# Late products of a hybrid layer in plain fp32, with the up projection's panels stationary

## The chip, the cores and the metric

The kernel runs as one program on 8 cores of one Trainium2 chip. The time is the device time of the slowest core, in microseconds (us). Each core computes 64 of the 512 latent tokens; for the convolution it also computes one row on either side, so that its products have 66 rows. Every core reads all weights of the layer.

## What is computed

One layer. The first half (modulated RMSNorm, input projection, latent attention, bidirectional S5 scan) is not touched by the change; its results are the attention branch, the S5 readout and the gate logits. The part that matters, cut from the reference (sh2, sc2, g1 and g2 are modulation vectors):

```
def rmsnorm(x, g):
    y = x * lax.rsqrt(jnp.mean(x * x, axis=-1, keepdims=True) + EPS)
    return y * g

def modulate(h, shift, scale):
    return h * (1.0 + scale) + shift

def ssm_glu(y, w_glu):                     # w_glu 512 x 2048
    val, gate = jnp.split(jax.nn.gelu(y) @ w_glu, 2, axis=-1)
    return val * jax.nn.sigmoid(gate)

def merge_branches(a, s, gate_logits, w_out):        # w_out 1024 x 1024
    ga, gs = jnp.split(gate_logits, N_BRANCH, axis=-1)
    return (jax.nn.sigmoid(ga) * a + jax.nn.sigmoid(gs) * s) @ w_out

def conv_ffn(h, p):                        # w_up 1024 x 5632, w_down 2816 x 1024
    u = dwconv3(h @ p["w_up"], p["conv_w"], p["conv_b"])
    val, gate = jnp.split(u, 2, axis=-1)
    return (jax.nn.silu(gate) * val) @ p["w_down"]

    s_l = ssm_glu(s5_readout(u, xs_f, xs_b, p), p["w_glu"])
    x = x + g1 * merge_branches(a_l, s_l, gl, p["w_out"])
    x = x + g2 * conv_ffn(modulate(rmsnorm(x, p["norm2_g"]), sh2, sc2), p)
```

All tensors are fp32.

## The kernel before

**Panels.** The weights stream from HBM as panels of 1 MB, [128 partitions x 2048] fp32, all on one DMA queue (SyncE's, SP), in the order of a list `STREAM`: first the modulation, the input projection and attention, and last the late stages: `glu` (4 panels), `wout` (4), `up` (22) and `down` (11). A panel lands in a slot of a ring (`ring`); the table `GIVEN_BACK` and the function `positions` decide which slot. From the glu panels on, 7 late slots (`LATE`) are there too, in memory that the scan's tables gave back. SP interleaves the first of these loads with the transfers of the S5 blocks b = 0 to 3: of each block the chunk kernels are written to HBM (`kf_scratch`, L598), read back as Toeplitz tiles (`TTm`, L605), and behind them stands a panel (L565).

**Split products.** PE multiplies plain fp32 in two passes per matmul, which the profile shows as two instructions (L2053, `perm`, is 44 matmuls and 88 instructions). The late stages use fp32r parts in place of it: ACT (or DVE) rounds a panel to `own_hi` (L542, or L544 on DVE), and POOL or DVE subtracts (L550) to make `ring_lo`. The strings `HI_BY` and `LO_BY` say which engine takes which panel; `OWN_HI` lists the 8 places for upper parts, and `LEAD` = 7 how many panels ahead of the conv steps the splits run. The activations are split likewise (`yT`, `mT`, `h2T`, each with `_hi` and `_lo`). `own_product` then does three products for each k: x_hi with w_hi, x_hi with w_lo, x_lo with w_hi (`three`, all recorded at L1699). The activations are stationary (66 or 67 columns loaded), and the weights move, 256 or 512 columns at a time. A panel of up holds 8 k-tiles of 256 columns, 128 of the value and 128 of the gate.

**The late stages, in order.** After the scan's last block (b = 3, on DVE: `W`, `tmpA`, `tmpB` of 128x768 and two scans, L1543), PE makes the S5 outputs (L1925, L1929), DVE turns them, ACT applies GELU, and glu starts. DVE multiplies each glu panel's result with the sigmoid of its gate and merges it with the attention branch (`s_sb`); `turn_merged` transposes it, wout follows. For each wout panel DVE makes a quarter of the new x (`wout_t`, `x1`), ACT sums its squares (`junk2`, L1102), and PE turns the quarter (`turn_x1`, L2034); DVE multiplies with the gain (`h2T`, `gained`). The norm's scale is not in `h2T`: it is applied afterwards to the rows of the up product by ACT (`up_rows`, `Usb`, L1120), where a 67th row carries the shift. `gate_rows(1)` (L1998) spreads the gate g2 over rows; POOL's `gdiag` (L829) feeds it.

**Up and conv.** For each up panel f: 24 products (66 + 1 rows), ACT scales and copies them out of PSUM (`Usb`), `turn_up` brings them back to channels on partitions with two products with `perm` (L2053), ACT does the convolution's centre tap (`cv`, L1129), DVE the other taps (L1172), ACT the SiLU, DVE the product and its two parts `actT` (L1662, L1164). After that the splits of panel f + 7 stand on DVE (`split_ahead`).

**Down.** `down_product` keeps the activations stationary and moves the panel's parts 512 columns at a time (L2076 to L2079), eight products a panel. The end adds the residual and writes out.

Of the kernel before, what the change touches and what calls it, by code (L numbers as in the profile page):

```python
# [81 lines left out]
def positions():  # L82
# [6 lines left out]
    for n, stage in enumerate(STREAM):  # L89
        n_of.setdefault(stage, []).append(n)  # L90
        slots = [SMALL] if stage == "kr" else list(range(RING if n < N_CQ else RING - 1 if n < N_MID else RING_MID)) + (list(LATE_SLOTS) if n >= N_LATE else [])
# [34 lines left out]
OWN_SPLIT = ("glu", "wout", "up", "down")  # L126
OWN_SPLIT_PANELS = [n for n, stage in enumerate(STREAM) if stage in OWN_SPLIT]
OWN_SPLIT_RANK = {n: i for i, n in enumerate(OWN_SPLIT_PANELS)}
OWN_HI = ((122, "u_group", 3 * NB, 0), (130, "u_group", 3 * NB, 0), (113, "y_mm", 2, 0), (97, "v_mm", 3, 0), (40, "y_mm", 4, 0),
          (189.375, "y_mm", 4, 0), (173.25, "gelu_done", 6, 8), (83.625, "merged_ready", 4, 11))  # L130


def upper_places():

    place, before, last = [], [], {}
    for s in range(len(OWN_SPLIT_PANELS)):
        i = min((i for i, p in enumerate(OWN_HI) if p[3] <= s), key=lambda i: last.get(i, -1))
        place.append(i)
        before.append(last.get(i))
        last[i] = s  # L140
    return place, before


OWN_HI_PLACE, OWN_HI_BEFORE = upper_places()
# [101 lines left out]
def build(nc, a, out):  # L246
    ctx = ExitStack()
    with ctx:
# [65 lines left out]
        yT_hi, yT_lo = at("yT_hi", 76.25, [P, NB, ROWS], F32R), at("yT_lo", 75, [P, NB, ROWS], F32R)  # L314
        mT_hi, mT_lo = at("mT_hi", 61, [P, KD, ROWS], F32R), at("mT_lo", 67.25, [P, KD, ROWS], F32R)

        h2T = at("h2T", 75, [P, KD, ROWS + 1])
        h2T_hi, h2T_lo = at("h2T_hi", 79.25, [P, KD, ROWS + 1], F32R), at("h2T_lo", 81.5, [P, KD, ROWS + 1], F32R)
# [1851 lines left out]
```

## Time and profile before

| what | us |
|---|---|
| runs | 556.94, 555.43, 556.63; median 556.63 |
| profiled execution, slowest core (core 7): first to last instruction | 555.4 |
| the other cores' spans | 547.2 to 554.2 |
| PE busy | 370.0 (67%) |
| DVE busy | 474.9 (86%) |
| POOL busy | 378.0 (68%) |
| ACT busy | 219.6 (40%) |

The profiled execution has no time of its own beside its span; the span is 1.2 us under the median of the runs. How to read the views: a row of the timeline is a start, a duration, an engine, a line and an operation with its output, its inputs and their shapes; successive like operations are joined (x3), and the bracket gives the idle time before and what ended it. PE is the matmul, PEld the load of its stationary operand. PEclk in a row of windows is the granted clock of TensorE in that stretch: 1.00 is 2.4 GHz, 0.50 is 1.2 GHz, and a value between them is a stretch with both.

### The profile page before, as it was taken

How to read it: one execution, taken by the hardware profiler on the slowest of the kernel's cores; microseconds unless marked ns; L12 is line 12 of the kernel's file. 1: busy time of each engine (PE TensorE's matmuls, PEld its weight loads, DVE VectorE, ACT ScalarE, POOL GpSimd, SP SyncE). 2: the span in 40 equal slices, each digit the busy share in tenths (PEclk: the TensorE clock that was granted, in tenths of full speed). 3: DMA queues.
4: the chain of work that ended last, by engine and by line, in shares of the span. 5: the costliest groups of instructions: out<-in, count | busy, mean ns of one | idle time of the engine just before them, and what ended most of it. 6: DMA issues, size and time to landing. Idle time of an engine off the chain costs nothing.

```text
span 555.4 us, 7392 instructions; the slowest of 8 cores (547.2 to 555.4 us)
## 1 busy us (share of the span) xinstructions
PE 370.0 (67%) x2673; PEld 291.4 (52%) x2673; DVE 474.9 (86%) x754; ACT 219.6 (40%) x387; POOL 378.0 (68%) x370
## 2 busy tenths in 40 slices
PE   2178387996599508788604972828567867677984
PEld 0043386884476206457503850616567867666842
DVE  6484999989899996684999999795889889899996
ACT  2663225310342002447401733533347354545670
POOL 0496999999999998998996047385753727263431
PEclk9779698999699858999955998868778969697989
DMA  7997850798618704630101465764327629094630
GB/s 223 278 348 248 253 207 1 257 335 249 228 9 294 299 4 157 196 141 11 40 0 26 139 187 170 258 273 159 149 83 293 238 99 334 29 333 171 188 126 19
DMA packets 22229, 97.89 MB, mean 176 GB/s; under 512 B 3600, under 2 KB 8560, under 8 KB 12082
## 3 DMA queue, kind: packets, MB, share of 16 engines
q1 hardware_dynamic: 21250, 95.73, 51.4%
q10 hardware_dynamic: 944, 1.70, 0.8%
q8 instruction: 21, 0.34, 0.3%
q14 instruction: 14, 0.11, 0.1%
HBM read 95.09 MB, written 2.33 MB: 175 GB/s over the span
## 4 chain that ended last, share of the span: by engine, by line
DVE 37%; PE 13%; issue 6%; ACT 3%; DMA 1%; ACTq 0%; DVEq 0%
DVE ring_lo L550 5%; PE ps L1699 5%; DVE cv L1172 3%; DVE W L1548 3%; DVE actT L1164 3%; DVE actT L1662 3%; DVE s_sb L1164 3%; DVE W L1164 3%; DVE cv L1164 3%; DVE h2T_lo L1164 2%; DVE tmpA L1164 1%; ACT own_hi L542 1%; DMA ring<-in_panels 1%; PE ps L1925 1%; DVE tmpB L1164 1%
## 5 line engine op out<-in xcount | busy, mean ns | idle before, releaser
L550 POOL TENSOR_TENSOR ring_lo<-ring,own_hi 128x2048 fp32r<-128x2048 f32 x23 | 113.4, 4953 | 92.5 <-ACT own_hi L542 54.3
L542 ACT ACTIVATE own_hi<-ring 128x2048 fp32r<-128x2048 f32 x37 | 70.1, 1904 | 6.6 <-DMA ring<-in_panels 6.6
L1699 PE MATMUL ps<-own_hi,h2T_hi 128*67 128x256 f32 x176 | 54.3, 308 | 1.4 <-DVE h2T_lo L1164 1.4
L550 DVE TENSOR_TENSOR ring_lo<-ring,own_hi 128x2048 fp32r<-128x2048 f32 x18 | 53.2, 2964 | 0.1
L1699 PE MATMUL ps<-ring_lo,h2T_hi 128*67 128x256 f32 x176 | 53.2, 302 | 0.0
L1699 PE MATMUL ps<-own_hi,h2T_lo 128*67 128x256 f32 x176 | 52.8, 300 | 0.0
L1269 DVE SCALAR_TENSOR_TENSOR ring<-ring,c_row 128x1024 f32<-128x1024 f32 x32 | 43.0, 1358 | 3.5 <-DMA ring<-in_panels 2.9
L702 POOL TENSOR_TENSOR E<-E,zp 128x256 f32<-128x256 f32 (+5 forms) x56 | 40.0, 714 | 4.4
L1699 PE MATMUL ps<-ring,hoT 128*66 128x256 f32 (+1 forms) x160 | 35.9, 382 | 5.9 <-DMA ring<-in_panels 5.9
L1699 PE MATMUL ps<-ring,cs 128*2 128x256 f32 x80 | 22.5, 446 | 24.5 <-DMA ring<-in_panels 24.4
L1925 PE MATMUL ps<-CP,SBD 128*10 128x128 f32 x256 | 11.9, 346 | 38.3 <-DVE SBD L1164 38.3
L1129 ACT ACTIVATE cv<-ps,VEC 128x64 f32<-128x64 f32 x44 | 15.2, 398 | 45.9 <-DVE actT L1164 45.9
L2053 PE MATMUL ps<-perm,Usb 67*128 67x66 f32 x88 | 14.7, 296 | 28.1 <-DVE cv L1172 28.1
L1699 PEld LDWEIGHTS ps<-ring,hoT 128*66 128x66 f32 x160 | 22.7, 144 | 18.5 <-issue 8.3
L702 POOL TENSOR_TENSOR pt<-E,zp 128x256 f32<-128x256 f32 (+5 forms) x56 | 32.3, 576 | 0.0
L1172 DVE SCALAR_TENSOR_TENSOR cv<-ps,VEC,cv 128x64 f32<-128x64 f32 x88 | 22.8, 281 | 8.9 <-ACT cv L1129 7.3
L1925 PEld LDWEIGHTS ps<-CP,SBD 128*10 128x10 f32 x256 | 8.1, 114 | 41.1 <-DVE SBD L1164 39.6
L2053 PEld LDWEIGHTS ps<-perm,Usb 67*128 67x128 f32 x88 | 13.4, 217 | 29.4 <-ACT Usb L1120 22.4
L1699 PEld LDWEIGHTS ps<-own_hi,h2T_hi 128*67 128x67 f32 x176 | 27.3, 155 | 1.8 <-DVE h2T_lo L1164 1.8
L1699 PEld LDWEIGHTS ps<-ring,cs 128*2 128x2 f32 x80 | 7.4, 95 | 38.7 <-issue 16.9
L1699 PEld LDWEIGHTS ps<-ring_lo,h2T_hi 128*67 128x67 f32 x176 | 27.2, 154 | 0.0
L1699 PEld LDWEIGHTS ps<-own_hi,h2T_lo 128*67 128x67 f32 x176 | 27.0, 153 | 0.0
(311 smaller groups left out, 1240.7 us busy)
## 6 DMA issues: line engine op xcount, KB each, us to landing
ring<-in_panels SPq DMA_DIRECT2D x79, 1024.0 KB, 7.2
xall<-in_x SPq DMA_DIRECT2D x1, 2048.0 KB, 15.1
TTm<-kf_scratch SPq DMA_DIRECT2D x32, 64.0 KB, 2.3
u_scratch<-ust ACTq DMA_DIRECT2D x6, 256.0 KB, 9.0
ring<-in_panels SPq DMA_DIRECT2D x2, 768.0 KB, 10.9
ustage<-u_scratch SPq DMA_DIRECT2D x8, 192.0 KB, 4.3
ring<-in_panels SPq DMA_DIRECT2D x2, 576.0 KB, 9.3
xall<-in_ctx SPq DMA_DIRECT2D x1, 1024.0 KB, 20.6
```

The costliest lines, as they stand in the source:

```text
L542: eng.activation(own_hi[OWN_HI_PLACE[s]][:, :], ring[SLOT[n]][:, :], ACT.Copy).then_inc(hi_made["A"], 1)
L550: eng.tensor_tensor(ring_lo[SLOT[n]][:, :], ring[SLOT[n]][:, :], own_hi[OWN_HI_PLACE[s]][:, :].bitcast(F32), ALU.subtract).then_inc(lo_mad ...
L702: ch(pool.tensor_tensor(o_, x_.to_broadcast(shape), y_.to_broadcast(shape), ALU.mult))
L1129: act.activation(cv[f % 2][:, v, :], bank[2 + f % 2][:, ROWS * v + 1:ROWS * v + 1 + OWN], ACT.Identity, scale=VEC[:, V_W1 + col:V_W1 + col ...
L1164: return V_.tensor_tensor(o_, x_, y_, op)
L1172: return V_.scalar_tensor_tensor(out=o_, in0=x_, scalar=s, in1=y_, op0=op0, op1=op1)
L1269: ins = V_.scalar_tensor_tensor(out=w[:, i, :] if last else vjunk[:, :], in0=w[:, i, :], scalar=1.0, in1=c_[:, :], op0=ALU.mult, op1=ALU.m ...
L1548: ch(V_.tensor_tensor_scan(w, r8[:, 16 * d + m:16 * d + m + 1].to_broadcast([P, NK]), w, 0.0, ALU.mult, ALU.add))
L1662: ch.step(V_.tensor_copy(actT[:, f, 0:OWN], cv[f % 2][:, 0, :]))
L1699: ins = pe.matmul(out_, w_, x_, start=(first and i == 0), stop=(last and i == len(wx) - 1))
L1925: pe.matmul(bank[Y_BANK[b]][32 * m:32 * m + WIN, P * g2:P * g2 + P], SBD[r][:, d, m, g2, :], CP_[b][:, r, d, m, GC * (1 - d):GC * (1 - d) ...
L2053: ins = pe.matmul(bank[2 + f % 2][:, ROWS * v:ROWS * v + ROWS], Usb[f % 3][:, P * v:P * v + P], perm[:, :], start=True, stop=True)
```

## The change

- The panels of glu, wout and up are no longer split. Their products are plain fp32, straight from the ring (`yT` and `mT` in place of their parts).
- In up the panel is stationary, 128x128 at a time, and the tokens move (66 columns): `up_product`. The result already has channels on partitions, so `Usb`, `up_rows` and `turn_up` go.
- The norm's scale is put on the rows of x (`x1n`), eight products with `perm` turn them, DVE multiplies with the gain and adds `shiftT`, which POOL makes from the shift and a mask (`col_mask`, one more small DMA).
- Only down is still split, all by ACT (`down_upper`) and DVE (`down_lower`): 5 panels during the up loop (`SPLIT_AT`), the other 6 after it. POOL has no split left.
- 10 late slots in place of 7, used in a fixed turn with ring slots 0 and 2 (`LATE_TURN`). SP issues three panels behind block b = 2 in place of one, and another ahead of the tiles of b = 3.

The core of the diff:

```diff
+LATE_TURN = list(LATE_SLOTS)[:9] + [0, 2] + list(LATE_SLOTS)[9:]
-HI_BY = "AAAA" + "AAAA" + ("AAAAD" * KF)[:KF] + "A" * (KF // 2)
-LO_BY = "PPPD" + "PPPD" + "PPPPD" + ("PDPDP" * KF)[:KF - 5] + ("DDP" * KF)[:KF // 2]
-LEAD = 7
+DOWN_HI = ((105, "yown_ready", 2), (173.25, "gelu_done", 6), (83.625, "merged_ready", 4), (40, "y_mm", 4), (189.375, "y_mm", 4))
+AHEAD = len(DOWN_HI)
+SPLIT_AT = (12, 14, 16, 18, 20)
...
                 if b == NB - 1:
-                    load(N_LATE + 2)
+                    load(N_LATE + 4)
...
-                if b in (1, 2):
-                    load(N_LATE + b - 1)
-            for n in range(N_LATE + 3, len(STREAM)):
+                if b == 1:
+                    load(N_LATE)
+                if b == 2:
+                    for i in range(1, 4):
+                        load(N_LATE + i)
+            for n in range(N_LATE + 5, len(STREAM)):
                 load(n)
...
             gate_diag(0)
-            for s in range(len(LO_BY)):
-                if s == WOUT_S:
-                    pool.wait_ge(grow_mm, 1)
-                    gate_diag(1)
-                if LO_BY[s] == "P":
-                    own_lower(pool, s)
+            pool.wait_ge(mask_in, 16)
+            sh = [P, KD, ROWS]
+            pool.tensor_tensor(shiftT[:, :, :], modb[:, 24:32, 0, None].to_broadcast(sh), col_mask[:, None, :].to_broadcast(sh),
+                               ALU.mult).then_inc(shiftT_ready, 1)
+            pool.wait_ge(grow_mm, 1)
+            gate_diag(1)
...
-            tt(row_scale[0:ROWS, :], own_st[:, 14:15], row_mask[0:ROWS, :], ALU.mult).then_inc(scale_ready, 1)
-            own_upper(V_, UP_S + 4)
-            own_lower(V_, UP_S + 4)
-            own_lower(V_, UP_S + 6)
+            ch.step(tt(row_scale[:, :], own_st[:, 14:15], row_mask[:, :], ALU.mult))
+            for j in range(2):
+                half = slice(512 * j, 512 * j + 512)
+                ts(x1n[:, half], x1[:, half], row_scale[:, 0:1]).then_inc(x1n_ready, 1)
+            V_.wait_ge(shiftT_ready, 1)
+            for j in range(2):
+                k = slice(4 * j, 4 * j + 4)
+                V_.wait_ge(x1_T, j + 1)
+                ch.step(tt(h2T[:, k, :], bank[j][:, 0:4 * ROWS].rearrange("p (k t) -> p k t", k=4),
+                           gain2[:, k, None].to_broadcast([P, 4, ROWS]), ALU.mult))
+                tt(h2T[:, k, :], h2T[:, k, :], shiftT[:, k, :], ALU.add).then_inc(h2_ready, 1)
...
-            def turn_up(f):
-
-                pe.wait_ge(up_read, f + 1)
-                if f < 2:
-                    pe.wait_ge(grow_ready, 2)
+            for j in range(2):
+                pe.wait_ge(x1n_ready, j + 1)
+                for k in range(4):
+                    ins = pe.matmul(bank[j][:, ROWS * k:ROWS * k + ROWS], x1n[:, P * (4 * j + k):P * (4 * j + k) + P], perm[0:ROWS, :],
+                                    start=True, stop=True)
+                ins.then_inc(x1_T, 1)
+
+
+            def up_product(f):
+                n = N_OF["up"][f]
+                loaded(pe, n)
                 if f >= 2:
                     pe.wait_ge(cv_D, 2 * (f - 2) + 2)
+                w = ring[SLOT[n]][:, :].rearrange("p (k v n) -> p k v n", k=KD, v=2)
                 for v in range(2):
-                    ins = pe.matmul(bank[2 + f % 2][:, ROWS * v:ROWS * v + ROWS], Usb[f % 3][:, P * v:P * v + P], perm[:, :], start=True, stop=True)
-                ins.then_inc(up_T, 1)
+                    for k in range(KD):
+                        if f == 0 and v == 0 and k % 4 == 0:
+                            pe.wait_ge(h2_ready, k // 4 + 1)
+                        ins = pe.matmul(own_bank("up", f)[:, ROWS * v:ROWS * v + ROWS], w[:, k, v, :], h2T[:, k, :],
+                                        start=k == 0, stop=k == KD - 1)
+                ins.then_inc(own_done, 1)
```

How the order of instructions moves, at three places. A row is line, operation, output<-inputs and shape of the output; a count at its end joins like instructions, and a plain fp32 matmul is one row entry here but two instructions in the profile.

PE, from wout's last panel to the first of up, before (`own_hi_*` and `ring_lo_*` are a panel's parts, `ident,x` the turns of x, `gdiag` the gate rows):

```order
L1699 MATMUL ps<-own_hi_233,mT_hi 66x256
L1699 MATMUL ps<-ring_lo_65,mT_hi 66x256
L1699 MATMUL ps<-own_hi_233,mT_lo 66x256
L2034 MATMUL ps<-ident,x_106 128x66 x2
L1998 MATMUL ps<-gdiag,ones 66x128 x8
L2034 MATMUL ps<-ident,x_106 128x66 x2
L1699 MATMUL ps<-own_hi_238,h2T_hi 67x256
L1699 MATMUL ps<-ring_lo_76,h2T_hi 67x256
L1699 MATMUL ps<-own_hi_238,h2T_lo 67x256
```

The same place in the change:

```order
L1619 MATMUL ps<-ring_61,mT 66x256 x8
L1619 MATMUL ps<-ring_62,mT 66x256 x8
L1619 MATMUL ps<-ring_63,mT 66x256 x8
L1904 MATMUL ps<-gdiag,ones 66x128 x8
L1944 MATMUL ps<-perm,x1n 128x66 x8
L1959 MATMUL ps<-h2T,ring_64 128x66 x16
L1959 MATMUL ps<-h2T,ring_49 128x66 x16
```

The turns of x no longer stand between wout panels; all eight stand behind the gate rows, and each up panel is 16 matmuls of 66 columns.

SP, the queue of the S5 tiles and the first late panels, before:

```order
L605 DMA TTm_213<-kf_scratch 16x8x128 x8
L565 DMA ring_57<-in_panels 128x2048
L598 DMA kf_scratch<-Kf 128x240
L565 DMA ring_58<-in_panels 128x2048
L605 DMA TTm_214<-kf_scratch 16x8x128 x8
L565 DMA ring_59<-in_panels 128x2048
```

In the change:

```order
L584 DMA TTm_217<-kf_scratch 16x8x128 x8
L543 DMA ring_57<-in_panels 128x2048
L543 DMA ring_58<-in_panels 128x2048
L543 DMA ring_59<-in_panels 128x2048
L577 DMA kf_scratch<-Kf 128x240
L543 DMA ring_60<-in_panels 128x2048
L584 DMA TTm_218<-kf_scratch 16x8x128 x8
L543 DMA ring_61<-in_panels 128x2048
```

Two more panels stand ahead of the last block's `kf_scratch` and `TTm`.

DVE, the end of the program, before (the last conv products and the splits of down):

```order
L1164 TENSOR_TENSOR cv_244<-cv_244,sl_246 128x64
L1662 CAST actT<-cv_244 128x64
L1164 TENSOR_TENSOR actT<-cv_244,actT 128x64
L550 TENSOR_TENSOR ring_lo_70<-ring_56,own_hi_236 128x2048
L1164 TENSOR_TENSOR cv_245<-cv_245,sl_247 128x64
L1662 CAST actT<-cv_245 128x64
L1164 TENSOR_TENSOR actT<-cv_245,actT 128x64
L550 TENSOR_TENSOR ring_lo_71<-ring_57,own_hi_237 128x2048
L550 TENSOR_TENSOR ring_lo_73<-ring_59,own_hi_233 128x2048
L550 TENSOR_TENSOR ring_lo_74<-ring_60,own_hi_238 128x2048
L1164 TENSOR_TENSOR ost<-ps,fold 64x512 x2
```

In the change:

```order
L1116 TENSOR_TENSOR cv_243<-cv_243,sl_245 128x64
L1589 CAST actT<-cv_243 128x64
L1116 TENSOR_TENSOR actT<-cv_243,actT 128x64
L528 TENSOR_TENSOR ring_lo_82<-ring_65,down_hi_236 128x2048
L528 TENSOR_TENSOR ring_lo_73<-ring_56,down_hi_237 128x2048
L528 TENSOR_TENSOR ring_lo_74<-ring_57,down_hi_238 128x2048
L528 TENSOR_TENSOR ring_lo_75<-ring_58,down_hi_239 128x2048
L528 TENSOR_TENSOR ring_lo_76<-ring_59,down_hi_240 128x2048
L528 TENSOR_TENSOR ring_lo_77<-ring_60,down_hi_236 128x2048
L1116 TENSOR_TENSOR ost<-ps,fold 64x512 x2
```

Six lower parts now stand in a row behind the last conv product, where three did.

## Rows read from the trace of the kernel before

**Rows 1.** The page, part 4: the chain that ended last, by line

```profile
DVE ring_lo L550 5%; PE ps L1699 5%; DVE cv L1172 3%; DVE W L1548 3%; DVE actT L1164 3%; DVE actT L1662 3%; DVE s_sb L1164 3%; DVE W L1164 3%; DVE cv L1164 3%; DVE h2T_lo L1164 2%; DVE tmpA L1164 1%; ACT own_hi L542 1%; DMA ring<-in_panels 1%; PE ps L1925 1%; DVE tmpB L1164 1%
```

**Rows 2.** The page, part 5: splits of POOL and ACT (busy, mean ns of one)

```profile
L550 POOL TENSOR_TENSOR ring_lo<-ring,own_hi 128x2048 fp32r<-128x2048 f32 x23 | 113.4, 4953 | 92.5 <-ACT own_hi L542 54.3
L542 ACT ACTIVATE own_hi<-ring 128x2048 fp32r<-128x2048 f32 x37 | 70.1, 1904 | 6.6 <-DMA ring<-in_panels 6.6
```

**Rows 3.** Timeline of DVE, the scan of block 2 and of block 3

```profile
316.63 0.92 DVE L1164 TENSOR_TENSOR W<-W,tmpA 128x768 f32<-128x768 f32 x1
...
321.89 1.72 DVE L1164 TENSOR_TENSOR tmpA<-W,E 128x40 f32<-128x40 f32 x1
...
330.19 3.56 DVE L1164 TENSOR_TENSOR W<-W,tmpA 128x768 f32<-128x768 f32 x1
...
338.98 7.60 DVE L1543 TENSOR_TENSOR_SCAN W<-decay,W 128x768 f32<-128x768 f32 x2
346.61 0.20 DVE L1164 TENSOR_TENSOR tmpA<-W,E 128x40 f32<-128x40 f32 x1
```

**Rows 4.** Timeline of POOL beside it

```profile
321.59 1.96 POOL L829 TENSOR_TENSOR gdiag<-ident,modb 128x1024 f32<-128x1024 f32 x1 [20.94 <-issue]
328.40 14.91 POOL L550 TENSOR_TENSOR ring_lo<-ring,own_hi 128x2048 fp32r<-128x2048 f32 x3 [4.85 <-ACT own_hi L542]
```

**Rows 5.** Windows: busy us (count) of PE, PEld, DVE, ACT, POOL; PEclk, DMA share, GB/s

```profile
337.40:348.60 11.20, 0.00 (x0) 0.00 (x0) 11.00 (x15) 3.19 (x2) 5.91 (x2) 0.72 0.26 107
348.60:352.90 4.30, 4.19 (x81) 3.07 (x81) 2.53 (x6) 1.12 (x4) 0.00 (x0) 0.54 0.50 168
...
401.30:405.70 4.40, 0.04 (x1) 0.00 (x0) 4.33 (x3) 0.00 (x1) 4.08 (x1) 0.78 0.91 344
405.70:409.50 3.80, 3.78 (x19) 3.78 (x20) 2.30 (x6) 3.11 (x7) 1.21 (x1) 0.50 0.02 4
409.50:521.20 111.70, 82.20 (x614) 80.61 (x612) 101.81 (x161) 60.97 (x104) 50.25 (x12) 0.84 0.53 192
...
444.70:449.70 5.00, 0.00 (x0) 0.00 (x0) 4.10 (x6) 1.90 (x5) 2.92 (x1) 0.50 0.36 147
449.70:455.00 5.30, 5.20 (x25) 5.23 (x26) 4.26 (x12) 2.98 (x8) 0.00 (x0) 0.50 0.01 3
455.00:463.00 8.00, 8.00 (x72) 8.00 (x71) 7.59 (x21) 7.02 (x13) 1.25 (x1) 1.00 0.70 253
...
549.50:555.40 5.90, 0.00 (x0) 0.00 (x0) 2.50 (x4) 0.55 (x1) 0.00 (x0) 0.88 0.17 44
```

**Rows 6.** Timeline of PE: plain fp32 panels with x stationary; a batch of outputs

```profile
223.65 3.64 PE L1699 MATMUL ps<-ring,hoT 128*66 128x256 f32 x16 [1.38 <-DMA ring<-in_panels]
...
330.31 7.08 PE L1699 MATMUL ps<-ring,oT 128*66 128x512 f32 x16 [2.43 <-DVE yturn L1500]
```

**Rows 7.** Timeline of PEld: 67x128 stationary operands of turn_up, at 0.50 and at 1.00

```profile
449.77 0.93 PEld L2053 LDWEIGHTS ps<-perm,Usb 67*128 67x128 f32 x4 [7.93 <-ACT Usb L1120]
450.57 0.23 PEld L1699 LDWEIGHTS ps<-own_hi,h2T_hi 128*67 128x67 f32 x1
...
455.34 0.53 PEld L2053 LDWEIGHTS ps<-perm,Usb 67*128 67x128 f32 x4
455.79 0.14 PEld L1699 LDWEIGHTS ps<-own_hi,h2T_hi 128*67 128x67 f32 x1
```

**Rows 8.** Timeline of DVE: a quarter of x, and the norm's tail

```profile
407.11 0.42 DVE L1164 TENSOR_TENSOR x<-x,wout_t 66x256 f32<-66x256 f32 x1
...
413.78 0.15 DVE L1639 TENSOR_REDUCE own_st<-own_st 66x1 f32<-66x4 f32 x1
...
416.04 0.15 DVE L1164 TENSOR_TENSOR row_scale<-own_st,row_mask 66x1 f32<-66x1 f32 x1
```

**Rows 9.** Timeline of DVE: a lower part with POOL idle

```profile
519.73 2.28 DVE L550 TENSOR_TENSOR ring_lo<-ring,own_hi 128x2048 fp32r<-128x2048 f32 x1
```

**Rows 10.** Timeline of SP: the queue around block 3

```profile
328.24 3.63 SPq L605 DMA_DIRECT2D TTm<-kf_scratch  x8
```

More of the change, by code:

```diff
@@ L90, in positions @@
         n_of.setdefault(stage, []).append(n)
[L91 removed]
+        slots = [SMALL] if stage == "kr" else list(range(RING if n < N_CQ else RING - 1 if n < N_MID else RING_MID))
         if n >= STREAM.index("wo"):
@@ L99, in release @@
             if i not in last:
-                return back.index(("late", i - LATE_SLOTS.start)) if i in LATE_SLOTS else -1
+                return -1
             stage = STREAM[last[i]]
             return back.index((stage, n_of[stage].index(last[i])))
-        s = min(slots, key=release)
+        s = LATE_TURN[(n - N_LATE) % len(LATE_TURN)] if n >= N_LATE else min(slots, key=release)
         slot.append(s)
@@ L121 @@
 SPLIT_RANK = {n: i for i, n in enumerate(SPLIT_PANELS)}
[L126 to L144, printed above, removed]
-HI_BY = "AAAA" + "AAAA" + ("AAAAD" * KF)[:KF] + "A" * (KF // 2)
-LO_BY = "PPPD" + "PPPD" + "PPPPD" + ("PDPDP" * KF)[:KF - 5] + ("DDP" * KF)[:KF // 2]
-LEAD = 7
-GLU_S, WOUT_S, UP_S, DOWN_S = 0, 4, 8, 8 + KF
+DOWN = N_OF["down"]
+N_DOWN = len(DOWN)
+DOWN_HI = ((105, "yown_ready", 2), (173.25, "gelu_done", 6), (83.625, "merged_ready", 4), (40, "y_mm", 4), (189.375, "y_mm", 4))
+AHEAD = len(DOWN_HI)
+SPLIT_AT = (12, 14, 16, 18, 20)
 def last_of(slot, n_end):
@@ L313, in build @@
         yT = at("yT", 78, [P, NB, ROWS])
[L314 to L318, printed above, removed]
+        mT = at("mT", 61, [P, KD, ROWS])
+        x1n = at("x1n", 67.25, [ROWS, D])
+        shiftT = at("shiftT", 71.25, [P, KD, ROWS])
+        col_mask = at("col_mask", 206.625, [P, ROWS])
+        h2T = at("h2T", 75, [P, KD, ROWS])
         gates = at("gates", 79.25, [ROWS, 2 * D])
@@ L1069, in own_gelu @@
                 act.activation(y[:, :, OWN + 1:ROWS], y_[:, :, n + 1, 0:1], ACT.Gelu_apprx_tanh).then_inc(gelu_done, 1)
-                act.wait_ge(gelu_done, 3 * part + 3)
-                act.activation(yT_hi[:, blocks, :], y, ACT.Copy).then_inc(y_hi, 1)
-            for p in range(2, 4):
-                own_upper(act, GLU_S + p)
             own_gelu(0, slice(0, NB - 1))
@@ L2059, in _ @@
-            for f in range(1, KF):
-                own_product("up", f, (h2T_hi, h2T_lo), KD, rows=ROWS + 1)
-                turn_up(f - 1)
+                    for k in range(KD):
[4 more added lines that the diff above has]
+                ins.then_inc(own_done, 1)
@@ L2063, in down_product @@
+            for f in range(KF):
+                up_product(f)
             def down_product(p):
-                w_hi, w_lo = own_parts(N_OF["down"][p], 2)
+                n = DOWN[p]
+                pe.wait_ge(down_lo_ready, p + 1)
+                w_hi, w_lo = (b_[:, :].rearrange("p (k n) -> p k n", k=2) for b_ in (down_hi[p % AHEAD], ring_lo[SLOT[n]]))
                 pe.wait_ge(act_ready, 2 * p + 2)
@@ L2083, in down_product @@
                         ins.then_inc(own_done, 1)
-            down_product(0)
-            turn_up(KF - 1)
-            for p in range(1, KF // 2):
+            for p in range(KF // 2):
                 down_product(p)
```

215 lines of the change are left out of this document (68 added, 147 removed).

## Prediction

> **What bounds the kernel now.** I read the chain of waits first. Its largest line is the lower parts, `ring_lo`, then the DVE lines of scan, merge and conv around it [rows 1]: the late stages are held by DVE, and DVE partly by the splits. The groups of instructions say why: POOL's 23 lower parts take 4.95 us each, where DVE alone takes 2.28 [rows 2, 9]. The timeline of DVE shows what they do to their neighbour. From the first `W` step to the first small `tmpA` step, block 2 of the scan takes 321.89 - 316.63 = 5.26 us, block 3 the same work in 346.61 - 330.19 = 16.42 [rows 3]; the difference is that POOL's three lower parts run from 328.40 on [rows 4]. One scan pair takes 7.60 us there. So DVE stands still beside a long POOL instruction. Even POOL's `gdiag` at 321.59 makes a 40-column step of DVE 1.72 us long, against 0.20 [rows 3, 4].
>
> Last I read windows by stage, with the granted clock [rows 5]. What the reader is to see is that the clock follows PE's gaps. Where PE is idle (337.4 to 348.6, 401.3 to 405.7, 444.7 to 449.7) it falls to 0.50, and PE then works on at 0.50 though it is busy all the time (3.78 of 3.80 us from 405.7, 5.20 of 5.30 from 449.7), until a run of wide products has lifted it to 1.00. Up takes 111.7 us for 22 panels, 5.1 each, with PE busy for 82.2 and DVE for 101.8: up is a DVE stage now.
>
> **The change, part by part**, against the span of 555.4.
>
> 1. *Scan and outputs.* POOL's lower parts go, so block 3 costs what block 2 cost: 16.42 - 5.26 = 11.2 us less. POOL's new `shiftT` (528 columns, beside 1.96 us for gdiag's 1024: 1.0) stands beside block 2's end and may hold DVE as gdiag did: +1.0 (bounds 0 and 1.0), net -10.2. PE then has no 11-us gap ahead of the last outputs, so these run at 1.00: 4.3 us x 0.54 = 2.3, -2.0. Glu starts at 354.6 - 12.2 = 342.4. Its panels have to be there by then; three are queued ahead, see the second rival.
>
> 2. *Glu and wout.* Plain fp32 costs PE more and the others nothing. A glu panel is 8 passes of 512 columns: 7.08 / 2 = 3.54 us; a wout panel is 16 of 256: 3.64 [rows 6]. Glu 14.2, the turn of the first half 0.5, wout 14.6, and 1.9 for what hides under nothing: the last glu panel's merge, partly beside half a wout panel, and the second turn with its copy. DVE's four short steps a panel (0.42 each, as [rows 8]) fit under 3.5. Wout ends at 342.4 + 31.2 = 373.6; before it ended at 401.3 [rows 5], where DVE and POOL waited on each other. Gain 27.7 so far.
>
> 3. *Tail between wout and up.* Before, 8.2 us (401.3 to 409.5). Now x must have its scale before anything is turned: 0.84 for the last quarter of x (two steps of 0.42), some 0.5 for its square and sum on ACT (the like step of DVE is 0.42), 2.4 for the norm's small steps (413.78 to 416.19) [rows 8], some 0.5 for the first half of `x1n`, then 16 passes with `perm` at 0.20 = 3.2 [rows 7]; `h2T`'s first half is made beside the second turn. 7.4, with a handoff 7.5 us, so up starts at 381.1, against 409.5. PE is idle for over 2 us of it and lightly used for the rest.
>
> 4. *Up, the disputed term.* A panel is 16 matmuls of two passes, so the stage has 22 x 32 = 704 passes, each with a load of a new 128-column stationary operand for 66 moving columns. The nearest rows are `turn_up`'s: 128 stationary columns, 66 moving, fp32. From the first load to the load behind the four, it takes 450.57 - 449.77 = 0.80 us at 0.50, 0.200 a pass, and 455.79 - 455.34 = 0.45 at 1.00, 0.1125 a pass [rows 7]. Twice the latter is 0.225. I take 0.2133 between the two for the low clock; the ends are 0.200 and 0.225. It is PE alone that sets the pace: the conv's steps on DVE and ACT are some 2 to 3 us a panel, `turn_up` and `Usb` are gone, and a panel arrives in about 3.1 us (1.05 MB at 344 GB/s [rows 5]).
>    At 0.50: 704 x 0.2133 = 150.2 us (6.8 a panel). At 1.00: 704 x 0.1125 = 79.2.
>    I choose 0.50. The tail lets PE idle and then gives it a few short products, the pattern after which the clock was at 0.50 at all three places of [rows 5]. What stood ahead of each rise was a run of the wide products of L1699, end to end. The stream of up is no such run: 66 columns move, and most of a pass is its load. Up ends at 381.1 + 150.2 = 531.3, where it ended at 521.2 before. The 28 us gained are spent, and 10 more.
>    The Trainium skill ("TensorE: Matmul & The Clock Gate", Part 1) says that the throttled state is the default and that sustained activity of the engine releases it; the trace agrees for wide products. Read literally, a busy PE would get back its 2.4 GHz in up as well; that is the first rival, and by it the sum would be its.
>
> 5. *Down and the end.* Five panels are split beside up, at no cost: DVE has 4 us free in each panel. The other six wait for places. Panel 5 takes that of panel 0, so ACT may start only when down's first product is done, some 3.5 us at the low clock (8 passes of 512 columns at twice 0.22, half a plain pass's 0.44 [rows 6]). Then 1.9 for ACT [rows 2], six lower parts of 2.28 on DVE, 13.7 [rows 9], ACT beside them, and the last product 1.8 with 0.5 of handoffs: 21.4. Then 5.9 for the end, as before [rows 5]. 27.3 us, where before it took 555.4 - 521.2 = 34.2, with POOL again beside DVE.
>
> Sum: 531.3 + 27.3 = 558.6 as a span, +3.2 on 555.4; with the 1.2 us by which the span lies under the median of the runs, **559.8 us**, 0.6% slower than 556.63. The price of a pass carries its bounds: 140.8 us and 158.4 for up, so 550.4 and 568.0; some 2 us more either way are for the unknown handoffs of steps 2, 3 and 5.
>
> **Rivals.**
>
> - *The clock comes back in up* (or never falls): 704 passes at 0.1125. Up is 71.0 shorter, the turn 1.4, down's first product 1.7: 559.8 - 74.1 = **485.7**. For it: PE would be without a gap for the whole stage, which it never is before (82.2 of 111.7), and the gap in the tail is shorter than the three seen. Against it: step 4, and the time is the slowest core's, so all 8 must be up. It decides from the first 10 us of up on. This is the rival on the other side. Chance 0.13, the case with a pace hidden under something else (the load lying beside the product before, so that even at 0.50 a pass costs no more than 0.11) included: it gives the same time.
> - *SP's queue holds the last block.* Three panels, 3 x 3.1 = 9.3 us of transfer, now stand ahead of block 3's `kf_scratch`, and one between it and its tiles; before, it was one and one. The tiles were issued at 328.24 and took 3.6 us to issue [rows 10]; they are needed at 338.5 instead of 348.7. If they are late, PE waits with the outputs and everything moves: up to +5, **564.8**. Against it: a block is 330.19 - 316.63 = 13.6 us [rows 3], so block 2's tiles are issued by 328.24 - 13.6 + 3.6 = 318.2, and three panels behind them would have landed by 328. It decides when the tiles land after 338.5. Chance 0.05.
> - *The change doesn't do what it says*: the order shows 16 matmuls of 66 columns for each up panel, three panels behind block 2's tiles, and six lower parts in a row at the end, so I give it nothing.
>
> **How the numbers follow.** A measurement can tell this kernel from itself to about 0.3%, 1.7 us: same is 555.0 to 558.3. The low-clock case has 0.82. Within it the time runs from 549 to 571, with its middle at 559.8: below 555.0 I put 0.14 of the 0.82 (a pass at 0.206 or less), 0.21 between, 0.47 above. The queue adds 0.05 to slower. Faster is 0.14 + 0.13 = 0.27, same 0.21, slower 0.52. The range 549 to 571 holds 0.80: it leaves out the 0.13 near 486 and 0.07 at its own ends. The bounds 550.4 and 568.0 lie in it.
>
> **What would show it.** Right: POOL without an instruction over 2 us late in the program, the scan of block 3 in 5 to 6 us, first glu product at about 342, first up product near 381, PEclk 0.50 through all of up with PE busy over 95%, 6.8 us a panel; first down product near 531 and six lower parts of 2.3 us in a row. Wrong: PEclk 1.00 in up with 3.6 us a panel (then the first rival and some 486 us); a pass far from 0.21 us at 0.50; PE waiting for `cv`, for a panel or for `down_lo` inside up; the outputs of block 3 waiting for `TTm`.

## The result and the profile after

The changed kernel takes 562.63 us in the median (561.95 to 563.11) against 556.52 for the kernel before: ratio 1.0113, 95% interval 1.0098 to 1.0129. It is 1.1% slower; 559.8 was forecast. The profiled execution took 562.39 us, with a span of 560.6 on its slowest core, core 2. Ratios and their intervals, here and below, leave out runs in which the cores of one die were over 1% longer at a lower granted clock.

The page of the changed kernel, its chain of waits (part 4) and the two leading groups of part 5, in the columns of [rows 1, 2]:

```profile
PE 43%; DVE 13%; DMA 3%; issue 2%; ACT 1%; SPq 1%; DVEq 0%
PE ps L1959 27%; PE ps L1619 7%; DVE W L1500 3%; PE ps L1982 2%; DVE W L1116 2%; PE ps L1984 2%; DVE tmpB L1116 1%; DVE tmpA L1116 1%; DMA kf_scratch<-Kf 1%; DMA ring<-in_panels 1%; DVE SBD L1116 1%; PE ps L1787 1%; PE ps L1776 1%; DMA TTm<-kf_scratch 1%; DVE smx L1405 1%
...
L1959 PE MATMUL ps<-h2T,ring 128*128 128x66 f32 x704 | 150.4, 421 | 0.3 <-DVE h2T L1116 0.3
L1959 PEld LDWEIGHTS ps<-h2T,ring 128*128 128x128 f32 x704 | 150.3, 333 | 0.4 <-issue 0.4
```

Where DVE led the chain before [rows 1], one line of PE holds 27% of it now: the up products, 704 passes in 150.4 us with 0.3 us of idle ahead. Two lines are new further down, `kf_scratch` and `TTm`; they come back below. The windows, as [rows 5]:

```profile
335.60:339.00 3.40, 0.01 (x2) 0.04 (x3) 2.50 (x6) 0.73 (x3) 0.00 (x0) 0.85 0.86 201
339.00:343.40 4.40, 4.40 (x81) 3.33 (x81) 0.00 (x0) 0.00 (x0) 0.00 (x0) 0.50 0.98 309
...
375.60:377.40 1.80, 1.80 (x17) 1.61 (x15) 1.01 (x4) 0.51 (x2) 0.00 (x0) 1.00 0.81 305
377.40:380.20 2.80, 0.07 (x2) 0.01 (x1) 2.38 (x14) 1.18 (x2) 0.00 (x0) 1.00 1.00 348
380.20:382.45 2.25, 1.99 (x17) 1.88 (x17) 1.34 (x4) 0.00 (x0) 0.00 (x0) 0.97 1.04 441
382.45:387.00 4.55, 4.55 (x22) 4.55 (x22) 0.64 (x2) 0.00 (x0) 0.00 (x0) 0.50 0.42 173
...
395.00:532.00 137.00, 137.00 (x644) 137.00 (x644) 43.48 (x145) 27.28 (x66) 0.00 (x0) 0.50 0.44 154
```

Up runs at 0.50 from its first pass to its last, with PE busy 137.0 of 137.0 us and DVE less than a third of it; on the other seven cores it does too. Note where the clock falls: PE stands idle from 377.4 to 380.2 and is still granted 1.00 there and, on this core, through nearly all of the turns; the fall comes at 382.4, just as up begins. A second gap stands earlier on this core: 3.4 us without work ahead of 339.0, and the last outputs run at 0.50. PE's timeline, with the turns of core 6 as the last row:

```profile
338.99 1.90 PE L1831 MATMUL ps<-CP,SBD 128*10 128x128 f32 x32 [3.46 <-DMA TTm<-kf_scratch]
...
345.84 10.46 PE L1619 MATMUL ps<-ring,yT 128*66 128x512 f32 x24
...
375.54 1.91 PE L1904 MATMUL ps<-gdiag,ones 128*66 128x128 f32 x16
380.19 2.00 PE L1944 MATMUL ps<-perm,x1n 66*128 66x66 f32 x16 [2.73 <-DVE x1n L1120]
382.45 17.95 PE L1959 MATMUL ps<-h2T,ring 128*128 128x66 f32 x83 [0.26 <-DVE h2T L1116]
...
376.25 3.26 PE L1944 MATMUL ps<-perm,x1n 66*128 66x66 f32 x16 [2.74 <-DVE x1n L1120]
```

The idle time ahead of the turns is the same on core 6, but they take 3.26 us in place of 2.00: there the clock fell within them. Over the eight cores they take 2.0 to 3.3 us, so the point of the fall differs by core; all eight are at 0.50 in up.

The gap ahead of 338.99 ended with a DMA: the tiles of block 3 came late. Of the eight cores only three waited for them, core 2 for 3.46 us, core 0 for 2.19 and core 6 for 1.35, and only cores 0 and 2 then made the outputs at the low clock. The timeline of SP on core 2, as [rows 10]:

```profile
317.08 1.38 SPq L543 DMA_DIRECT2D ring<-in_panels  x3
324.60 0.33 SPq L577 DMA_DIRECT2D kf_scratch<-Kf  x1
324.97 2.06 SPq L543 DMA_DIRECT2D ring<-in_panels  x1
331.69 3.64 SPq L584 DMA_DIRECT2D TTm<-kf_scratch  x8
```

From `kf_scratch` to the tiles that read it back it takes 7.1 us. The timelines of DVE beside the scan, as [rows 3], and of POOL:

```profile
318.94 1.92 POOL L811 TENSOR_TENSOR gdiag<-ident,modb 128x1024 f32<-128x1024 f32 x1 [21.11 <-issue]
320.83 1.07 POOL L820 TENSOR_TENSOR shiftT<-modb,col_mask 128x528 f32<-128x528 f32 x1
...
319.02 1.90 DVE L1116 TENSOR_TENSOR tmpB<-W,E 128x40 f32<-128x40 f32 x1
320.85 1.11 DVE L1116 TENSOR_TENSOR tmpA<-W,E 128x40 f32<-128x40 f32 x1
...
328.31 0.92 DVE L1116 TENSOR_TENSOR W<-W,tmpA 128x768 f32<-128x768 f32 x1
...
333.58 0.20 DVE L1116 TENSOR_TENSOR tmpA<-W,E 128x40 f32<-128x40 f32 x1
```

Block 3 takes 333.58 - 328.31 = 5.27 us, against 16.42 before [rows 3]. The two long small steps are the ones beside `gdiag` and `shiftT` on POOL. Last, the splits behind up, from the timelines of DVE and ACT:

```profile
538.27 13.30 DVE L528 TENSOR_TENSOR ring_lo<-ring,down_hi 128x2048 fp32r<-128x2048 f32 x6 [2.27 <-ACT down_hi L522]
...
536.33 11.12 ACT L522 ACTIVATE down_hi<-ring 128x2048 fp32r<-128x2048 f32 x6 [1.28 <-PE ps L1984]
```

### The profile page after: what moved, and what is told of

The parts are those of the page before. It is cut to its first block, busy times and chain, and to the rows that moved or that the text cites. A ratio compares the mean times of both kernels' runs of the same rounds, so it can differ in the third digit from the quotient of the medians.

```text
span 560.6 us, 7314 instructions; the slowest of 8 cores (551.5 to 560.6 us)
## 1 busy us (share of the span) xinstructions
PE 438.3 (78%) x2721; PEld 355.1 (63%) x2721; DVE 366.6 (65%) x735; ACT 164.0 (29%) x333; POOL 265.7 (47%) x348
## 4 chain that ended last, share of the span: by engine, by line
PE 43%; DVE 13%; DMA 3%; issue 2%; ACT 1%; SPq 1%; DVEq 0%
PE ps L1959 27%; PE ps L1619 7%; DVE W L1500 3%; PE ps L1982 2%; DVE W L1116 2%; PE ps L1984 2%; DVE tmpB L1116 1%; DVE tmpA L1116 1%; DMA kf_scratch<-Kf 1%; DMA ring<-in_panels 1%; DVE SBD L1116 1%; PE ps L1787 1%; PE ps L1776 1%; DMA TTm<-kf_scratch 1%; DVE smx L1405 1%
## 5 line engine op out<-in xcount | busy, mean ns | idle before, releaser
L1959 PE MATMUL ps<-h2T,ring 128*128 128x66 f32 x704 | 150.4, 421 | 0.3 <-DVE h2T L1116 0.3
L1959 PEld LDWEIGHTS ps<-h2T,ring 128*128 128x128 f32 x704 | 150.3, 333 | 0.4 <-issue 0.4
L528 DVE TENSOR_TENSOR ring_lo<-ring,down_hi 128x2048 fp32r<-128x2048 f32 x11 | 24.8, 2290 | 3.3 <-ACT down_hi L522 3.3
L811 POOL TENSOR_TENSOR gdiag<-ident,modb 128x1024 f32<-128x1024 f32 x2 | 3.8, 1913 | 45.3 <-PE ps L1904 24.2
L1619 PE MATMUL ps<-kv_hi,h_hi 128*128 128x288 f32 x48 | 15.1, 314 | 12.1 <-DVE h_lo L1116 12.1
L1619 PE MATMUL ps<-w_hi,h_hi 128*128 128x512 f32 x48 | 20.1, 419 | 3.1 <-DVE ring_lo L497 3.1
L522 ACT ACTIVATE down_hi<-ring 128x2048 fp32r<-128x2048 f32 x11 | 20.6, 1911 | 1.3 <-PE ps L1984 1.3
L751 POOL TENSOR_TENSOR E<-E,pt 128x256 f32<-128x256 f32 (+5 forms) x28 | 19.5, 695 | 2.2
L758 POOL TENSOR_TENSOR E<-E,pt 128x256 f32<-128x256 f32 (+5 forms) x28 | 19.1, 683 | 2.2
L1619 PE MATMUL ps<-ring_lo,h_hi 128*128 128x512 f32 x48 | 19.8, 413 | 0.0
L1619 PE MATMUL ps<-w_hi,h_lo 128*128 128x512 f32 x48 | 19.6, 409 | 0.0
```

The lines of the kernel that those rows point to most:

```text
L522: act.activation(down_hi[p % AHEAD][:, :], ring[SLOT[n]][:, :], ACT.Copy).then_inc(down_hi_ready, 1)
L528: dve.tensor_tensor(ring_lo[SLOT[n]][:, :], ring[SLOT[n]][:, :], down_hi[p % AHEAD][:, :].bitcast(F32), ALU.subtract).then_inc(down_lo_rea ...
L751: ch(pool.tensor_tensor(e[0][:, :, :, new], e[0][:, :, :, new], t1, ALU.subtract))
L758: ins = pool.tensor_tensor(e[1][:, :, :, new], e[1][:, :, :, new], t1, ALU.add)
L1619: ins = pe.matmul(out_, w_, x_, start=(first and i == 0), stop=(last and i == len(wx) - 1))
L1959: ins = pe.matmul(own_bank("up", f)[:, ROWS * v:ROWS * v + ROWS], w[:, k, v, :], h2T[:, k, :], start=k == 0, stop=k == KD - 1)
```

## The experiments

All are edits of the changed kernel. The ratio is to the kernel before, run on the same chip. A filler is a product of 512 moving columns whose result nobody reads.

| run | edit | median us | ratio, 95% interval |
|---|---|---|---|
| e1_fill | fillers in the tail | 489.71; 559.98; 562.41; 560.50 | none |
| e2_wide | panels move in up | 494.54 (493.01 to 519.14) | 0.8870 (0.8841 to 0.8900) |
| e3_sp | SP's order of before | 560.12 | 1.0058 (1.0044 to 1.0072) |
| e4_pool | POOL busy beside block 3 | 572.73 | 1.0282 (1.0250 to 1.0315) |
| e5_fill_more, e5_again | more fillers | 490.53, 489.57 | 0.8835 (0.8810 to 0.8860), 0.8842 (0.8820 to 0.8864) |
| e6_fill_sp | e5 and e3 | 489.48 | 0.8827 (0.8798 to 0.8856) |
| e7_lift | fillers behind the tail | 499.21 (497.03 to 527.04) | 0.8974 (0.8943 to 0.9005) |
| e8_wide_sp | e2 and e3 | 502.75 (490.07 to 508.25) | see below |
| e9_double | 132 columns move | 490.64 | 0.8831 (0.8801 to 0.8860) |
| e10_all | e9, e1 and e3 | 504.82 | 0.9106 (0.9093 to 0.9120) |
| e11_double_sp | e9 and e3 | 505.10 | 0.9117 (0.9055 to 0.9178) |

**e1_fill: does the gap cost the clock, or the stream of up itself?**

```diff
             gate_rows(1)
+            for _ in range(6):
+                pe.matmul(bank[5][:, :], ident[:, :], gdiag[:, 0:4, :], start=True, stop=True)
```

> Six products of 512 columns whose results nobody reads are added behind the gate rows (2.7 us of PE), so that PE doesn't stand idle in the tail between wout and up. Theory A (the gap in the tail is what costs the clock; the stream of 66-column products would hold 2.4 GHz if it began with it): PEclk 1.00 through up, 0.113 us a pass, 79 us for up in place of 150, so some 70 us less than the changed kernel, 490 to 495. Theory B (the stream of 66-column products cannot hold 2.4 GHz itself, gap or not): the clock falls within the first panels, up stays near 150 us, and the time within 1 us of the changed kernel, 562 to 564.

In the profiled run all eight cores had spans of 481 to 488 us. Windows of its core 0, and the up group:

```profile
380.00:384.00 4.00, 3.74 (x34) 3.63 (x34) 1.65 (x4) 0.00 (x0) 0.00 (x0) 1.00 1.01 373
384.00:460.00 76.00, 76.00 (x683) 76.00 (x683) 42.05 (x149) 27.97 (x68) 0.00 (x0) 1.00 0.84 288
...
L1961 PE MATMUL ps<-h2T,ring 128*128 128x66 f32 x704 | 78.8, 275 | 0.3 <-DVE h2T L1116 0.3
```

The same 704 passes take 78.8 us in place of 150.4. So theory A holds: the stream of up keeps 2.4 GHz if it begins with it. In the other three runs 3, 2 and 2 of the eight cores had spans of 556 to 561 us at mean clocks of 0.78 to 0.79, the others 477 to 489 at 0.89 to 0.91. No trace was kept of these three, but the 70 us or so between the two groups are what up costs more at 0.50. Up then is an all-or-nothing stage on each core, and the slowest core is the time.

**e5_fill_more, e5_again: where do those cores lose it?** One filler more between the two turns and two behind them.

```diff
+            filler(6)
             for j in range(2):
...
                 ins.then_inc(x1_T, 1)
+                filler((1, 2)[j])
```

> The six filler products of e1, one more behind the first half of the turns and two behind the second. In e1 all cores held 2.4 GHz in one run (489.7 us) and one to three of eight lost it in the others (560 to 562). Theory A2 (a core loses it where the turns, 66 columns moving, and the 0.26 us wait for h2T fall together; wide products between them prevent that): no core falls, every run 490 to 492. Theory B2 (the stream of up itself is near the edge and loses the clock by chance somewhere in its 79 us): again some runs near 560.

> e5 once more, beside e10 on the same chip: 489 to 492 in every run if the fillers hold the clock on all cores. One run near 560 would show that the fillers only make the loss rarer.

Ten runs, 489.0 to 492.7, no core lost in any. Theory A2 holds in its outcome: with fillers beside the narrow turns no core falls. That the turns and the wait behind them were the place, and not the length of the whole tail, was not taken apart further.

**e7_lift: does a lost clock come back?**

```diff
+            for _ in range(10):
+                pe.matmul(bank[5][:, :], ident[:, :], gdiag[:, 0:4, :], start=True, stop=True)
             for f in range(KF):
                 up_product(f)
```

> The tail keeps its gap, and ten filler products of 512 columns stand behind the turns, ahead of up's first product, on the path. Theory (a run of wide products gets a lost clock back, and the stream of up then holds it, with no gap between): they start at 1.2 GHz and end at 2.4, 6 to 9 us, and up takes 79 us: 497 to 501. Rival (the clock of the stream is decided by something else than the clock it begins with): up at 150 us after them, 569 to 572.

499.21, as the theory had it. Windows of its core 0, the gap in the tail, fillers, fillers, up:

```profile
377.00:381.00 4.00, 1.71 (x11) 1.71 (x11) 2.42 (x13) 0.77 (x2) 0.00 (x0) 0.86 1.00 348
381.00:387.00 6.00, 6.00 (x13) 3.28 (x13) 1.59 (x4) 0.00 (x0) 0.00 (x0) 0.52 0.77 326
387.00:393.00 6.00, 6.00 (x15) 2.66 (x14) 0.00 (x0) 0.00 (x0) 0.00 (x0) 1.00 0.01 3
393.00:470.00 77.00, 77.00 (x691) 76.89 (x689) 41.17 (x145) 27.02 (x68) 0.00 (x0) 1.00 0.82 275
```

The wide products start at 0.50, end at 1.00, and up holds that for the 77 us shown. They cost 11 us of path on this core and give 71 back.

**e9_double: is it the moving side?** The tail is left as it is; each up product moves the tokens twice, and the second copy isn't read. (The gate's half of the result stands further along in the bank for that, and its readers with it.)

```diff
-                        ins = pe.matmul(own_bank("up", f)[:, ROWS * v:ROWS * v + ROWS], w[:, k, v, :], h2T[:, k, :],
+                        ins = pe.matmul(own_bank("up", f)[:, 256 * v:256 * v + 2 * ROWS].rearrange("p (a t) -> p a t", a=2),
+                                        w[:, k, v, :], h2T[:, k, None, :].to_broadcast([P, 2, ROWS]),
```

> The changed kernel with its gap left in the tail and nothing added to it, but each product of up moves h2T twice (132 columns in place of 66, the second copy is not read). Theory (a pass is bounded by the load of 128 columns, the moving side idles half of it, and a stream with so idle a moving side doesn't get a lost clock back): at 1.2 GHz a pass stays near 0.22 us although twice as much moves, the clock then comes back to 2.4 in the first panels, up takes 80 to 87 us, and the time is 492 to 500, some 65 us less for twice the columns. Rival 1 (load and moving add up in a pass): 0.32 us a pass at 1.2 GHz. Rival 2 (the clock is lost for another reason, such as 128-column loads): up stays at 1.2 GHz, 150 to 158 us, 562 to 570.

490.64, 72 us less for twice the moved columns, just below the 492 to 500 expected. Windows of its core 4 from the turns on, and the group:

```profile
377.00:381.00 4.00, 2.95 (x16) 2.96 (x16) 2.15 (x7) 0.00 (x0) 0.00 (x0) 0.69 1.00 336
381.00:384.50 3.50, 3.50 (x17) 3.50 (x17) 0.87 (x2) 0.00 (x0) 0.00 (x0) 0.50 0.87 363
384.50:388.00 3.50, 3.50 (x30) 3.50 (x29) 0.22 (x1) 0.70 (x2) 0.00 (x0) 0.88 0.08 33
388.00:462.00 74.00, 74.00 (x658) 74.00 (x657) 41.66 (x149) 27.27 (x66) 0.00 (x0) 1.00 0.86 291
...
L1959 PE MATMUL ps<-h2T,ring 128*128 128x132 f32 x704 | 81.8, 279 | 0.0
```

At 0.50 it makes 17 passes in 3.5 us, 0.21 each, the price of the 66-column pass; at 1.00, 658 in 74 us, 0.112. So the second 66 columns cost nothing in a pass, whose load fills it (PEld busy 3.50 of 3.50 us); rival 1, that load and moving add up, is out. And the clock comes back about 4 us after up's start on this core, and within 5 us on all eight, where with 66 columns it stayed down for 150. The 128-column loads are the same in both, so rival 2 is out too: it is by the moved columns that the stage that gets its clock back differs from the one that doesn't.

**e2_wide: the stationary side alone.** Plain fp32 is kept, and the panels move again:

```diff
-            for f in range(KF):
-                up_product(f)
+            for f in range(KF):
...
+                    own_product("up", f, h2T, KD)
+                    turn_up(f - 1)
+            turn_up(KF - 1)
```

with ACT's copy `Usb` and two transposes by `ident` a panel.

> Undoes one part alone: in up the tokens are stationary again (66 columns loaded) and the panels move, 256 columns, in plain fp32; ACT copies the rows out and PE turns them with two transposes a panel. Theory (up is slow because 128-column loads at 1.2 GHz set the pace, not because of plain fp32): a panel takes 3.64 us of products and 0.45 of turns at 2.4 GHz, 22 panels 90 us in place of 150; PEclk back to 1.00 within the first two panels; 503 to 510 in all. Rival (plain fp32 itself is the cost, or the clock stays at 1.2 GHz): at 1.2 GHz 22 x 8.2 = 180 us, 590.

494.54, 8 us below the low end of the forecast. Its core 1 on PE's timeline:

```profile
382.13 9.45 PE L1628 MATMUL ps<-ring,h2T 128*66 128x256 f32 x32
391.42 0.28 PE L1965 MATMUL ps<-ident,Usb 66*128 66x66 f32 x2
391.54 3.62 PE L1628 MATMUL ps<-ring,h2T 128*66 128x256 f32 x16
394.99 0.28 PE L1965 MATMUL ps<-ident,Usb 66*128 66x66 f32 x2
395.12 3.62 PE L1628 MATMUL ps<-ring,h2T 128*66 128x256 f32 x16
```

The first two panels start low. The turn of a panel adds some 0.1 us to its products and not the 0.45 that I took from `perm` [rows 7]: from the third panel's first product to the fourth's it takes 395.12 - 391.54 = 3.58 us, where 4.09 were expected, 11 us less over 22 panels. The low clock of the first two panels takes some 2 of them back. The rest of the change, without the stationary panels, is worth -11%: the stationary panels at 1.2 GHz cost 68 us and turn it into +1.1%.

**e3_sp: the queue.** Only SP's order is taken back.

```diff
-                    load(N_LATE + 4)
+                    load(N_LATE + 2)
...
-                    for i in range(1, 4):
-                        load(N_LATE + i)
-            for n in range(N_LATE + 5, len(STREAM)):
+                    load(N_LATE + 1)
+            for n in range(N_LATE + 3, len(STREAM)):
```

> Only the place of the first late loads on SP's queue goes back to that of before: one panel behind block 2's tiles, one ahead of block 3's, the rest behind them. Theory (the three panels hold up block 3's scratch write and tiles; PE waits 3.5 us for TTm and then makes the outputs at 1.2 GHz): outputs start when SBD is ready, 335.7 in place of 339.0, and run at 2.4 GHz, so 3.3 + 2.2 = 5.5 us less, 557 to 558. Rival (the panels are then late for glu instead): the same 562 to 563, with PE waiting for ring in glu.

560.12, a ratio lower by 0.0055, 3.1 us (by the two intervals 2 to 4); 5.5 were expected. SP's queue and PE on its core 2:

```profile
325.55 0.34 SPq L577 DMA_DIRECT2D kf_scratch<-Kf  x1
325.94 0.43 SPq L543 DMA_DIRECT2D ring<-in_panels  x1
327.30 3.63 SPq L584 DMA_DIRECT2D TTm<-kf_scratch  x8
...
336.63 1.06 PE L1830 MATMUL ps<-CP,SBD 128*10 128x128 f32 x32
...
340.73 9.60 PE L1618 MATMUL ps<-ring,yT 128*66 128x512 f32 x22
```

The tiles are issued 1.7 us after the scratch write, the outputs run at full clock (1.06 against 1.90 us) and glu starts 5.1 us sooner on this core. But not all cores had waited so long: glu began between 337.1 and 345.8 us over the eight cores of the changed kernel, and between 340.1 and 341.8 here. The slowest gained 4.1, not all of which reached the median.

**e4_pool: is it POOL that held DVE?**

```diff
+            pool.wait_ge(y_turned, NB - 1)
+            for _ in range(6):
+                gate_diag_again()
+            gate_diag(0)
```

(one more write stands in the old place ahead of `shiftT`.)

> POOL writes gdiag seven more times (1.9 us each, 13 us in all, the same values), the last six and the real one beside block 3 of the scan, where the kernel before had POOL's lower parts. Theory (a long POOL instruction stops DVE, and that was the 11 us of the scan): block 3's steps take 16 us or so in place of 5.3, outputs start at about 346 in place of 339, and the time is 6 to 9 us longer, 569 to 572. Rival (the scan was slowed by the lower parts' memory traffic, 128x2048 of fp32r, or by ACT's splits, and not by POOL as such): the scan stays at 5.3 us and the time at 562 to 563.

572.73, 10.1 us longer, just above the 569 to 572 expected. DVE and POOL on its core 3:

```profile
331.27 0.92 DVE L1125 TENSOR_TENSOR W<-W,tmpA 128x768 f32<-128x768 f32 x1
...
334.80 6.65 DVE L1504 TENSOR_TENSOR_SCAN W<-decay,W 128x768 f32<-128x768 f32 x2
...
347.42 2.68 DVE L1125 TENSOR_TENSOR SBD<-tmpA,tmpB 64x80 f32<-64x80 f32 x4
...
331.43 15.79 POOL L819 TENSOR_TENSOR gdiag<-ident,modb 128x1024 f32<-128x1024 f32 x6 [6.45 <-DVE yturn L1461]
```

From the first `W` step to the end of `SBD` it takes 347.42 + 2.68 - 331.27 = 18.8 us, beside 7.3 in the changed kernel (335.62 - 328.31). The steps up to `tmpA` alone came to 10.2, less than the 16 expected; the rest of the delay sits in the short steps behind. These writes touch no panel and no fp32r, and POOL's instructions by themselves make the delay, so the rival is out. The Trainium skill ("SBUF — State Buffer", SBUF: two separate sides) says that VectorE and GpSimd share a port pair as an exclusive lock, which an instruction of GpSimd, or one of VectorE with two SBUF inputs beside a GpSimd one that reads SBUF, holds for its whole length. The trace of the changed kernel agrees: a 40-column step of DVE with two inputs, 0.20 us otherwise, lasts 1.90 beside a POOL instruction of 1.92.

**e6_fill_sp, e8_wide_sp, e10_all, e11_double_sp: combinations.**

> e5 and the order of the first late loads on SP's queue as in e3, the candidate for a version that beats both. If the gains add up (e3 gave 3 us in the median): 487 to 489. Rival (at 3.6 us a panel the stream of up waits for panels once the three early loads are gone): PE waits for ring in up, 490 to 495.

489.48 us, just above the 487 to 489 expected; the intervals of e6 and e5 overlap. No core lost the clock, and no wait for a panel shows in up. Whether the queue's 3 us are in it can't be told.

> e2 (tokens stationary, panels moving, plain fp32, turns back) with e3's order on SP's queue. If the two gains add up: 494.5 - 3 = 491 to 492. If the early panels were what kept up fed at 4.1 us a panel: 494 or more, with PE waiting for ring.

Two runs took 490.1 and 490.5, 4 us under e2, and three took 502.8 to 508.3. Their pairs of cores (6 and 7; 0 and 1; 2 and 3) had spans of 500 to 507 at mean clocks of 0.82 to 0.87, the others 481 to 488 at 0.89 to 0.91. The kept trace is of a run without such cores.

> The candidate for the best version: e9's double moving columns, e1's six filler products in the tail and e3's order on SP's queue. Theory (the double columns make up lose no time by the clock: a core that comes to up at 1.2 GHz has it back within 3 to 4 us, and with the fillers most cores never lose it; a pass costs 0.113 us either way): no run near 560, and 486 to 489. Rival (one of the fixes makes the other worthless, the slowest core is one that lost the clock): 490, as e9 and e5 alone.

504.82: the forecast was 486 to 489 and is wrong. No run is near 560, but a third level appears. Windows of its core 3:

```profile
380.00:384.00 4.00, 4.00 (x38) 4.00 (x37) 0.39 (x1) 0.39 (x2) 0.00 (x0) 1.00 0.99 326
390.00:480.00 90.00, 90.00 (x646) 88.19 (x645) 46.12 (x152) 29.64 (x68) 0.00 (x0) 0.81 0.66 233
```

> e10 without its fillers: double moving columns, e3's order on SP's queue, the gap in the tail as in the changed kernel. e10 took 504.8 because the granted clock was 0.81 from about 386 us on, on most cores of every run. Theory (the six wide products in the tail, with no gap ahead of up and the double columns behind, bring that level on): without them up runs at 1.00 after its first 3 to 4 us, no core shows 0.81 in up, and the time is 488 to 490, 1 to 2 below e9. Rival (the double columns bring it on once e3's order makes all cores reach up at the same time): 0.81 in up again, 503 to 508.

505.10 without the fillers as well: my theory, that the fillers bring it on, falls, and its rival's number came out. In the profiled run cores 0, 1, 4 and 5 had it (spans of 500 to 502), the other four not (482 to 486). Windows of core 1 and of core 3:

```profile
390.00:460.00 70.00, 70.00 (x519) 70.00 (x518) 32.54 (x116) 19.59 (x55) 0.00 (x0) 0.81 0.76 242
...
390.00:460.00 70.00, 70.00 (x609) 69.11 (x608) 42.07 (x142) 25.38 (x64) 0.00 (x0) 1.00 0.83 287
```

The rival's reason, cores that reach up at the same time, is not borne out with its number: the cores begin up between 373.4 and 377.5 us, not all at once, and the four without the low level are the first, third, fifth and seventh of them.

## Why the prediction came out as it did

- *Step 4, up*: right in mechanism and size. 150.4 us for 704 passes, 0.2136 each, against 150.2 and 0.2133, at 0.50 throughout. Its rows gave 0.200 to 0.225 and no reason for 0.2133 between them, so that the size came out to 0.2 us is luck; within 10 us it was worked out. What step 4 gave as the reason holds in both halves: the gap before (e1, e5) and the narrow stream behind it (e7, e9). The first rival (0.13) did not come, yet it describes a real state of this kernel: e1's 489.7 lies 4.0 us over its 485.7, and the late tiles of step 1 (3.1 us in e3) would explain most of that. What parts the kernel from it are 2.8 us of PE idle in the tail.
- *Step 1*: block 3's scan fell to 5.27 us as said, and e4 puts it on POOL. But glu began at 345.8 on the slowest core, not at 342.4, and the outputs ran at 0.50. This is the step that failed: it takes it that PE has no gap there. The second rival, which had 0.05, is what happened, on top of the forecast, on three of the eight cores, the slowest among them; outputs that wait for `TTm` were listed as a sign of being wrong. The working against that rival compared the wrong moment: three panels landed by 328 was held against tiles needed at 338.5, but in between the scratch write, issued at 324.60 behind the panels, has to land before SP may issue the tiles, and that took 7.1 us against 1.7 in e3. e3 prices it at 3.1 us. That the forecast and this make 562.9, near the 562.63 measured, is in part luck: glu began 3.4 us later than forecast, steps 2 and 3 gave back 2.0, and step 5 and the larger distance of the span to the median added 1.5.
- *Step 2*: glu and wout took 375.7 - 345.8 = 29.9 us, 31.2 forecast.
- *Step 3*: 375.7 to 382.45, 6.8 us in place of 7.5, as the turns still ran at 1.00 on this core (2.0 us, not 3.2; on cores 3 and 6 they took the 3.3).
- *Step 5*: the size was right and the limit was not. Down's first product held the splits as said (ACT from 536.33), and the six lower parts took 13.3 us. But PE was behind, not DVE: five panels were ready, and 88 passes, the first panel at the low clock, kept it busy from 532.6 to 554.6, without a wait for `ring_lo`. That this takes 22.0 us where the sum by DVE gave 21.4 is luck.
- The span came to 560.6 against 558.6, and it lies 2.0 us under the median, not 1.2. The 0.3% bound was met: slower.

## What to carry to other kernels

With a 128-column stationary operand in plain fp32, a pass took as long with 132 moving columns as with 66. Up as a stream of 66-column passes kept the clock that it began with: 1.2 GHz for 150 us in the changed kernel, 2.4 GHz for its 79 us in e1, e5 and e7. So look at what stands right ahead of such a stage. Some 2.8 us of PE idle there cost 71 us of up. A few unread wide products bought them back, on all cores only when they also stood beside the narrow turns, and so did moving columns that cost nothing (489.5 us for the best of these, 12% under the kernel before). And count what waits behind a bulk load through each hop of a round trip, not only to the last consumer.
